# Three-product matmuls of a split-weight transformer: the low-weight pass moved to the end of each weight unit

## The chip, the cores and the metric

One core of one Trainium2 chip runs the whole program in one launch. The metric is the device time of an execution in microseconds (us). Before the change the median of three runs was 4395.71 us (4371.15 to 4398.68).

## The reference

Two blocks in float32 over 512 tokens of width 1024. The first has two layers, each with a SwiGLU feed-forward, three kinds of attention behind one input projection, an output projection and a second feed-forward. The second has four branches (forgetting attention, a gated linear recurrence, stick-breaking attention, attention to a memory), a gated mix and a feed-forward with a short convolution.

```python
def swiglu(x, w_gate, w_up, w_down):
    return (jax.nn.silu(x @ w_gate) * (x @ w_up)) @ w_down

def hybrid_layer(x, pos, ...):
    x = x + 0.5 * swiglu(rmsnorm(x, ffn1_norm), ffn1_w_gate, ffn1_w_up, ffn1_w_down)
    h = rmsnorm(x, mix_norm) @ w_in
    ...
    x = x + jnp.concatenate([o_a, o_b, o_c], axis=-1) @ w_out
    x = x + 0.5 * swiglu(rmsnorm(x, ffn2_norm), ffn2_w_gate, ffn2_w_up, ffn2_w_down)
    return x

def second_block(x, mem, ...):
    h = _rms(x, attn_norm_g[l])
    ...
    branches = jnp.stack([y_fox, y_lru, y_sb, y_mem], axis=2)
    gates = jax.nn.sigmoid(proj("gates").reshape(b, s, N_BRANCH, D_MODEL) + b_gate[l])
    projected = jnp.einsum('bsnc,ncd->bsnd', branches, w_branch[l])
    x = x + jnp.sum(gates * projected, axis=2) @ w_out[l]
    h2 = _rms(x, ffn_norm_g[l])
    gate_pre = _causal_dwconv(h2 @ w_u[:, :D_FF_2], ffn_conv_w[l], ffn_conv_b[l])
    x = x + (jax.nn.silu(gate_pre) * (h2 @ w_u[:, D_FF_2:])) @ w_down[l]
    return x
```

## The kernel before

Activations stay in SBUF, transposed, as 8 tiles of 128 features by 512 tokens. Weights come in units of 128x1024 float32 through a ring of 4 slots: SyncE loads a unit, ScalarE rounds it to its high part (fp32r), VectorE subtracts that from the raw weight to give the low part, in the place of the raw one, and TensorE uses it and frees the slot. Inputs are split in the same way into high and low tiles. Each product is the sum of three matmuls: high weight with high input, low weight with high input, high weight with low input. Before a unit TensorE waits for its low part, which comes last; then it takes the 8 sub-tiles of the unit one after the other, three matmuls each, 24 in all. In the first tile after a norm it also waits for each input tile just before its three matmuls.

Of the kernel before, what the change touches and what calls it, by code (L numbers as in the profile page):

```python
# [86 lines left out]
def build(nc, A, out):  # L87
# [123 lines left out]
    def product3(pe, bank, wh, wl, xh, xl, start, stop):  # L211
# [2 lines left out]
        pe.matmul(bank, wl, xh, start=False, stop=False)  # L214
        return pe.matmul(bank, wh, xl, start=False, stop=stop)  # L215

    def split_ready(pe, q, c):
        pe.wait_ge(w_lo, q * RING + (c + 5))

# [164 lines left out]

    def ffn_pe(pe, q, c, f, h_ready):
        def tile(qq, cc, bank, ready=None):
            split_ready(pe, qq, cc)
            for k in range(KT):
                if ready:
                    ready(k)  # L390
                last = products(pe, bank, cc, slice(k * P, (k + 1) * P), HH[:, k, :], HL[:, k, :],
                                k == 0, k == KT - 1)
            last.then_inc(w_used, 1)

        with pe.Fori(0, FT // 2) as i:
            for t in range(2):
                j = f * FT + i * 2 + t
                pe.wait_ge(silu_done, j + 1)

                tile(q + i, c + 2 * t, B[2 * t][:, :], None if t else lambda k: h_ready(pe, k))  # L400
                pe.wait_ge(gu_done, j + 1)
                tile(q + i, c + 2 * t + 1, B[2 * t + 1][:, :])
        down_pe(pe, q + FT // 2, c, f)

    def down_pe(pe, q, c, f):
        def rows(qq, cc, k, start=False, stop=False, order=range(KT)):
            split_ready(pe, qq, cc)
            for m in order:
                if start and m == 0:
                    pe.wait_ge(gu_done, f * FT + FT + 2)  # L410
                last = products(pe, B[m][:, :], cc, slice(m * P, (m + 1) * P), GH[:, k, :], GL[:, k, :],
                                start, stop)
                if stop:
                    last.then_inc(dn_done, 1)
            if stop:
                pe.drain()
                pe.sem_inc(w_used, 1)
            else:
                last.then_inc(w_used, 1)
        pe.wait_ge(gl_done, f * FT + (FT - 1 + 2))  # L420
        rows(q, c, 0, start=True, order=[4, 5, 6, 7, 0, 1, 2, 3])
        pe.wait_ge(gl_done, f * FT + (FT + 2))
        pass_wait(pe)
        with pe.Fori(0, 4) as i:
            for t in range(4):
                rows(q + i, c + 1 + t, i * 4 + (1 + t))
        for t in range(5):
            rows(q, c + 17 + t, 17 + t, stop=(t == 4))


    def g(name, kb, shape, dt=F32):
# [95 lines left out]
    def unit_starts(items, s):  # L527
        return s == 0 or items[s]["unit"] != items[s - 1]["unit"]
# [42 lines left out]
    def project_pe_parts(pe, q, c, items, p0, r0, xh, xl, ready=None, width=S, hn0=0, post_ready=None, hook=None,  # L571
# [3 lines left out]
        for s in range(len(items) + 2):  # L575
            if hook:
                hook(pe, s)
            if s < len(items):
                x = items[s]
                if unit_starts(items, s):  # L580
                    split_ready(pe, q, c + x["unit"] + x["units"] - 1)
                pe.wait_ge(pj_ev, p0 + (s + 5 - len(banks.proj)))
                for k in range(x["kt"]):
                    if ready and s == 0:
                        ready(pe, k)
                    last = product3(pe, banks.acc(s)[0:x["M"], 0:width], x["columns"](WH, c + x["unit"], k),
                                    x["columns"](WL, c + x["unit"], k), xh(k, s), xl(k, s), k == 0, k == x["kt"] - 1)
                if alone(items, s):
                    last.then_inc(w_used, 1)
                else:  # L590
                    last.then_inc(pj_mm, 1)
                if unit_ends(items, s) and not alone(items, s):
                    pe.drain()
                    pe.sem_inc(w_used, x["units"])

            if s - 2 >= 0 and s - 2 < len(items) and items[s - 2]["kind"] == "hnorm":
                rr, hn, nc_ = todo[s - 2]
                pe.wait_ge(hn_rr, hn + 1)
                pe.wait_ge(post_done, r0 + (rr + 3 - len(banks.post)))
                for t in range(width // P):  # L600
                    src = RR[:, rr % 2, t:t + 1].to_broadcast([P, P]) if nc_ == 1 else TMP[:, t * P:(t + 1) * P]
                    last = pe.transpose(banks.out(rr)[:, t * P:(t + 1) * P], src, c_block(C_ID))
                last.then_inc(post_mm, 1)

            if 1 <= s <= len(items) and items[s - 1]["kind"] not in ("copy", "skip"):
                x = items[s - 1]
                r += 1
                M, rows = x["M"], x["rows"]
                if r == 0 and post_ready:
                    post_ready(pe)  # L610
                pe.wait_ge(pj_ev, p0 + (s + 4))
                if x["kind"] == "hnorm":
                    hn = hn0 + x["hn"]
                    todo[s - 1] = (r, hn, x["nc"])
                    stat = banks.stat(x["hn"], r, width // P * x["nc"])
                    if banks.stat_bank is None:
                        pe.wait_ge(post_done, r0 + (r + 3 - len(banks.post)))
                    for t in range(width // P):
                        for n, b in enumerate(x["sq"]):
                            last = pe.matmul(stat[:, t * x["nc"]:(t + 1) * x["nc"]],  # L620
                                             SG[:, b, t * P:(t + 1) * P],
                                             IND[:, :] if x["nc"] == 2 else ONE[:, 0:1],
                                             start=(n == 0), stop=(n == len(x["sq"]) - 1))
                    last.then_inc(hn_st, 1)
                    yield
                    continue
                pe.wait_ge(post_done, r0 + (r + 3 - len(banks.post)))
                pass_wait(pe)
                bank = banks.out(r)
                if x["kind"] == "v":  # L630
                    for t in range(width // P):
                        last = pe.transpose(bank[:, t * M:(t + 1) * M], T[0:M, r % 2, t * P:(t + 1) * P],
                                            CON[0:M, C_ID, 0:M])
                else:
                    src = T[0:M, r % 2, 0:S] if x["kind"] == "rope" else x["dst"][x["rows"]] \
                        if x["dst"].shape[0] == M else x["dst"]
                    last = pe.matmul(bank[0:M, :], CON[rows, C_R32 if x["cos"] else C_R64, 0:M], src,
                                     start=True, stop=True)
                last.then_inc(post_mm, 1)
            yield  # L640
# [387 lines left out]

    def out_pe(pe, q, c, x0, ready):
        for m in range(KT):  # L1030
            split_ready(pe, q, c + m)
            if m >= 4:
                pe.wait_ge(x_done, x0 + (m - 3))
            for k in range(KT):
                if m == 0:
                    ready(pe, k)
                last = products(pe, B[m % 4][:, :], c + m, slice(k * P, (k + 1) * P), HH[:, k, :], HL[:, k, :],
                                k == 0, k == KT - 1)
            last.then_inc(w_used, 1)

    def out_dve(dve, q, c):
        dve.drain()
# [387 lines left out]
    def branch_pe(pe, c, b, ready):  # L1430
        hh, hl = h_parts()

        def tile(i, cc, bank, xh, xl):
            split_ready(pe, i, cc)
            for k in range(KT):
                last = products(pe, bank, cc, slice(k * P, (k + 1) * P), xh(k), xl(k), k == 0, k == KT - 1)
            last.then_inc(w_used, 1)

        with pe.Fori(0, KT // 2) as i:
            for t in range(2):  # L1440
# [243 lines left out]
    def lru_pe(pe, c):  # L1684
        hh, hl = h_parts()
        with pe.Fori(0, 4) as i:
            for t in range(4):
                split_ready(pe, i, c + t)
                pe.wait_ge(lx_done, i * 4 + (t + 1))
                for k in range(KT):  # L1690
                    last = products(pe, B[t][:, :], c + t, slice(k * P, (k + 1) * P), hh(k), hl(k), k == 0,
                                    k == KT - 1)
                last.then_inc(w_used, 1)
            pe.wait_ge(bd_in, i * 64 + 64)
            for t in range(2):
                pe.wait_ge(lc_done, i * 2 + (t + 1))
# [50 lines left out]
    def up2_pe(pe, c, f, h_ready):  # L1747
        hh, hl = h_parts()

        def tile(i, cc, bank, ready=None):  # L1750
            split_ready(pe, i, cc)
            for k in range(KT):
                if ready:
                    ready(k)
                last = products(pe, bank, cc, slice(k * P, (k + 1) * P), hh(k), hl(k), k == 0, k == KT - 1)
            last.then_inc(w_used, 1)
        with pe.Fori(0, FT // 2) as i:
            for t in range(2):
                j = i * 2 + t
# [344 lines left out]
```

## Time and profile before

| | |
|---|---|
| median of 3 runs | 4395.71 us (4371.15 to 4398.68) |
| profiled execution, its own time | 4399.7 us |
| its span in the profile | 4398.1 us |
| mean granted TensorE clock | 0.922 of full |
| TensorE matmul busy | 4204.7 us, 96%, 18044 matmuls |
| TensorE weight load busy (overlaps) | 3204.3 us, 73%, 18044 loads |
| VectorE, ScalarE, GpSimd busy | 1622.8 (37%), 1456.9 (33%), 255.7 us (6%) |
| low part of a unit on VectorE (line 205) | 571 times, 1289 ns each |
| high part of a unit on ScalarE (line 198) | 571 times, 1049 ns each |
| three lines of the products (213, 214, 215) | 3240 + 880 + smaller groups each |

Matmuls are pipelined, so their busy times overlap (a mean of about 0.39 us each, though they start closer together); a busy TensorE is one that always has a matmul under way. A wait is put down to the releaser that came last.

### The profile page before, as it was taken

How to read it: one execution, taken by the hardware profiler on the slowest of the kernel's cores; microseconds unless marked ns; L12 is line 12 of the kernel's file. 1: busy time of each engine (PE TensorE's matmuls, PEld its weight loads, DVE VectorE, ACT ScalarE, POOL GpSimd, SP SyncE). 2: the span in 40 equal slices, each digit the busy share in tenths (PEclk: the TensorE clock that was granted, in tenths of full speed). 3: DMA queues.
4: the chain of work that ended last, by engine and by line, in shares of the span. 5: the costliest groups of instructions: out<-in, count | busy, mean ns of one | idle time of the engine just before them, and what ended most of it. 6: DMA issues, size and time to landing. Idle time of an engine off the chain costs nothing.

```text
span 4398.1 us, 51559 instructions
## 1 busy us (share of the span) xinstructions
PE 4204.7 (96%) x18044; PEld 3204.3 (73%) x18044; DVE 1622.8 (37%) x2652; ACT 1456.9 (33%) x2370; POOL 255.7 (6%) x283
## 2 busy tenths in 40 slices
PE   8999989999999999999999989999999999789999
PEld 6887755688878887645788877766677668567888
DVE  3323564333233324753333243323232223534542
ACT  3222323332222223324322243334333452533331
POOL 1100000011001100000011000000000000100110
PEclk9999977799989999957899979978799999899999
DMA  3332310023323323200233322211112103222333
GB/s 102 96 100 93 82 42 20 25 81 96 99 73 97 99 96 88 65 16 10 67 95 97 104 80 60 69 43 34 29 55 71 43 25 87 61 72 77 95 97 99
DMA packets 494700, 312.19 MB, mean 71 GB/s; under 512 B 10545, under 2 KB 476081, under 8 KB 494289
## 3 DMA queue, kind: packets, MB, share of 16 engines
q1 hardware_dynamic: 490848, 300.76, 23.6%
q0 software_dynamic: 2544, 7.34, 0.5%
q8 instruction: 87, 1.43, 0.1%
q10 hardware_dynamic: 1152, 2.10, 0.1%
q14 instruction: 69, 0.56, 0.0%
HBM read 307.61 MB, written 2.16 MB: 70 GB/s over the span
## 4 chain that ended last, share of the span: by engine, by line
PE 73%; issue 19%; DVE 2%; ACT 2%; PEld 1%; POOL 1%; DVEq 0%; PEldq 0%; ACTq 0%; POOLq 0%
PE bank L213 19%; PE bank L214 19%; PE bank L215 19%; PE bank L917 4%; PE bank L935 4%; PE bank L924 2%; PE bank L255 1%; PE bank L1479 1%; PE bank L1485 1%; PE bank L1499 1%; PE bank L1488 1%; POOL h_lo L298 1%; PE bank L1015 0%; ACT L681 0%; PE bank L1491 0%
## 5 line engine op out<-in xcount | busy, mean ns | idle before, releaser
L213 PE MATMUL bank<-h_hi,w_hi 128*128 128x512 f32 (+3 forms) x3240 | 1300.1, 401 | 59.3 <-DVE w_lo L205 29.7
L214 PE MATMUL bank<-h_hi,w_lo 128*128 128x512 f32 (+3 forms) x3240 | 1279.7, 395 | 0.0
L215 PE MATMUL bank<-h_lo,w_hi 128*128 128x512 f32 (+3 forms) x3240 | 1277.7, 394 | 0.0
L205 DVE TENSOR_TENSOR w_lo<-w_raw,w_hi 128x1024 fp32r<-128x1024 f32 x571 | 736.1, 1289 | 1207.8 <-ACT w_hi L198 1201.7
L198 ACT ACTIVATE w_hi<-w_raw 128x1024 fp32r<-128x1024 f32 x571 | 598.3, 1049 | 594.5 <-DMA w_raw<-in_ffn_w_down 319.4
L213 PEld LDWEIGHTS bank<-h_hi,w_hi 128*128 128x128 f32 (+3 forms) x3240 | 612.4, 189 | 236.4 <-issue 34.3
L215 PEld LDWEIGHTS bank<-h_lo,w_hi 128*128 128x128 f32 (+3 forms) x3240 | 611.7, 189 | 141.2 <-issue 3.0
L214 PEld LDWEIGHTS bank<-h_hi,w_lo 128*128 128x128 f32 (+3 forms) x3240 | 613.5, 189 | 132.7 <-issue 4.0
L213 PE MATMUL bank<-g_hi,w_hi 128*128 (+1 forms) x880 | 342.3, 389 | 0.0
L214 PE MATMUL bank<-g_hi,w_lo 128*128 (+1 forms) x880 | 342.3, 389 | 0.0
L215 PE MATMUL bank<-g_lo,w_hi 128*128 (+1 forms) x880 | 342.3, 389 | 0.0
L382 POOL TENSOR_TENSOR g_lo<-gu_ring,g_hi 128x512 f32 x110 | 142.5, 1295 | 1048.3 <-ACT g_hi L356 838.6
L356 ACT ACTIVATE g_hi<-gu_ring 128x512 f32 x88 | 55.7, 633 | 424.3 <-DVE gu_ring L368 424.3
L214 PEld LDWEIGHTS bank<-g_hi,w_lo 128*128 128x128 f32 x880 | 165.2, 188 | 34.6
L215 PEld LDWEIGHTS bank<-g_lo,w_hi 128*128 128x128 f32 x880 | 165.2, 188 | 34.6
L213 PEld LDWEIGHTS bank<-g_hi,w_hi 128*128 128x128 f32 x880 | 165.2, 188 | 33.7
L255 PE MATMUL bank<-ones,s_ring 128*128 128x1 f32 x688 | 122.2, 313 | 37.5 <-ACT s_ring L240 32.5
L255 PEld LDWEIGHTS bank<-ones,s_ring 128*128 128x128 f32 x688 | 121.5, 279 | 42.4 <-ACT s_ring L240 33.9
L368 DVE TENSOR_TENSOR gu_ring<-s_ring,bank 128x512 f32<-128x512 f32 x88 | 60.6, 688 | 241.5 <-PE bank L215 241.5
L353 ACT ACTIVATE s_ring<-bank 128x512 f32<-128x512 f32 x88 | 52.7, 599 | 246.8 <-PE bank L215 246.8
L213 PE MATMUL bank<-branch_hi,w_hi 128*128 128x512 f32 x256 | 100.9, 394 | 13.2 <-POOL branch_lo L1681 13.2
L673 ACT ACTIVATE t_ring<-bank 128x512 f32<-128x512 f32 (+4 forms) x66 | 37.5, 568 | 227.2 <-PE bank L215 171.6
(314 smaller groups left out, 4032.1 us busy)
## 6 DMA issues: line engine op xcount, KB each, us to landing
w_raw<-in_w_in SPq DMA_DIRECT2D x161, 512.0 KB, 3.8
w_raw<-in_ffn_w_gate SPq DMA_DIRECT2D x88, 512.0 KB, 3.8
w_raw<-in_ffn_w_up SPq DMA_DIRECT2D x88, 512.0 KB, 3.8
w_raw<-in_ffn_w_down SPq DMA_DIRECT2D x88, 512.0 KB, 3.4
w_raw<-in_w_up SPq DMA_DIRECT2D x44, 512.0 KB, 3.8
w_raw<-in_w_branch SPq DMA_DIRECT2D x32, 512.0 KB, 3.7
w_raw<-in_w_out SPq DMA_DIRECT2D x24, 512.0 KB, 3.9
w_raw<-in_w_down SPq DMA_DIRECT2D x22, 512.0 KB, 3.5
```

What stands on the lines that cost most here:

```text
L198: act.activation(WH[:, slot(c), 0:w], RAW[:, slot(c), 0:w], ACT.Copy).then_inc(w_hi, 1)
L205: dve.tensor_tensor(WL[:, slot(c), 0:w], RAW[:, slot(c), 0:w], WH[:, slot(c), 0:w].bitcast(F32), ALU.subtract).then_inc(w_lo, 1)
L213: pe.matmul(bank, wh, xh, start=start, stop=False)
L214: pe.matmul(bank, wl, xh, start=False, stop=False)
L215: return pe.matmul(bank, wh, xl, start=False, stop=stop)
L255: last = pe.matmul(stat_bank[:, t:t + 1], SG[:, k % 2, t * P:(t + 1) * P], ONE[:, 0:1], start=(k == 0 and t == 0), stop=(k == n - 1), skip ...
L356: act.activation(GH[:, i * 2 + t, :], GU[:, t, :], ACT.Copy).then_inc(gh_done, 1)
L368: dve.tensor_tensor(GU[:, t, :], SG[:, t, :], B[2 * t + 1][:, :], ALU.mult).then_inc(gu_done, 1)
L382: pool.tensor_tensor(GL[:, i * 2 + t, :], GU[:, t, :], GH[:, i * 2 + t, :].bitcast(F32), ALU.subtract).then_inc(gl_done, 1)
L917: last = pe.matmul(at.scores(n, x["width"]), ql, kr, start=(a == 0), stop=(a == len(x["qk"]) - 1))
L924: last = pe.transpose(at.turned(m, kt * P, (kt + 1) * P), at.probs(m, S)[:, kt * P:(kt + 1) * P], c_block(C_ID))
L935: last = pe.matmul(B[bank][rows, x["i"] * P:(x["i"] + 1) * P], x["v"](kt, vc), GU[:, m % 2, kt * P:(kt + 1) * P], start=(kt == 0), stop=(k ...
```

## The change

In every weight unit but the last of each down projection and the small one of the forget gate, the 16 matmuls with the high weight (high and low input) now run first, behind a wait for the high part alone. The wait for the low part follows, and then the 8 matmuls with the low weight. The same matmuls run as before; their order and the waits differ.

```diff
+    def tile_products(pe, q, c, bank, xh, xl, ready=None):
+
+        pe.wait_ge(w_hi, q * RING + (c + 1))
+        for k in range(KT):
+            cols = slice(k * P, (k + 1) * P)
+            if ready:
+                ready(k)
+            pe.matmul(bank, WH[:, slot(c), cols], xh(k), start=(k == 0), stop=False)
+            pe.matmul(bank, WH[:, slot(c), cols], xl(k), start=False, stop=False)
+        split_ready(pe, q, c)
+        for k in range(KT):
+            last = pe.matmul(bank, WL[:, slot(c), k * P:(k + 1) * P], xh(k), start=False, stop=(k == KT - 1))
+        return last
...
     def ffn_pe(pe, q, c, f, h_ready):
         def tile(qq, cc, bank, ready=None):
-            split_ready(pe, qq, cc)
-            for k in range(KT):
-                if ready:
-                    ready(k)
-                last = products(pe, bank, cc, slice(k * P, (k + 1) * P), HH[:, k, :], HL[:, k, :],
-                                k == 0, k == KT - 1)
-            last.then_inc(w_used, 1)
+            tile_products(pe, qq, cc, bank, *h_parts(), ready).then_inc(w_used, 1)
...
     def down_pe(pe, q, c, f):
-        def rows(qq, cc, k, start=False, stop=False, order=range(KT)):
-            split_ready(pe, qq, cc)
+        def rows(qq, cc, k, start=False, order=range(KT)):
+            pe.wait_ge(w_hi, qq * RING + (cc + 1))
             for m in order:
                 if start and m == 0:
                     pe.wait_ge(gu_done, f * FT + FT + 2)
...
+                w = WH[:, slot(cc), m * P:(m + 1) * P]
+                pe.matmul(B[m][:, :], w, GH[:, k, :], start=start, stop=False)
+                pe.matmul(B[m][:, :], w, GL[:, k, :], start=False, stop=False)
+            split_ready(pe, qq, cc)
+            for m in order:
+                last = pe.matmul(B[m][:, :], WL[:, slot(cc), m * P:(m + 1) * P], GH[:, k, :], start=False, stop=False)
+            last.then_inc(w_used, 1)
...
@@ lru_pe (the recurrent stage)
-                split_ready(pe, i, c + t)
                 pe.wait_ge(lx_done, i * 4 + (t + 1))
-                for k in range(KT):
-                    last = products(pe, B[t][:, :], c + t, slice(k * P, (k + 1) * P), hh(k), hl(k), k == 0,
-                                    k == KT - 1)
-                last.then_inc(w_used, 1)
+                tile_products(pe, i, c + t, B[t][:, :], hh, hl).then_inc(w_used, 1)
```

The projections (project_pe_parts), the branch and output projections and the last up projection are rewritten in the same way.

## Rows read from the trace of the kernel before

**Rows 1.** Busy us (and count) per engine, TensorE clock, DMA, in a steady stretch.
```profile
1000.00:1200.00 200.00, 200.00 (x884) 165.62 (x883) 60.02 (x51) 53.97 (x66) 18.13 (x14) 1.00 0.32 97
```

**Rows 2.** TensorE's waits over the span: releaser, total us, times, longest us.
```profile
PE bank L213 <- DVE w_lo L205: 29.7, 3, 9.9
PE bank L213 <- DVE h_lo L273: 18.0, 8, 2.3
...
PE bank L213 <- POOL h_lo L298: 2.6, 8, 0.4
```

**Rows 3.** Timeline at the first norm and the recurrent stage: start, us, engine, line.
```profile
43.10 0.50 PE L213 MATMUL bank<-h_hi,w_hi 128*128 128x512 f32 x1 [0.33 <-POOL h_lo L298]
...
3767.39 1.06 ACT L198 ACTIVATE w_hi<-w_raw 128x1024 fp32r<-128x1024 f32 x1
...
3768.47 1.23 DVE L205 TENSOR_TENSOR w_lo<-w_raw,w_hi 128x1024 fp32r<-128x1024 f32 x1 [3.15 <-ACT w_hi L198]
...
3769.83 0.79 PE L213 MATMUL bank<-h_hi,w_hi 128*128 128x512 f32 x1 [9.92 <-DVE w_lo L205]
```

More of the change, by code:

```diff
@@ L410, in rows, with last_rows @@
                     pe.wait_ge(gu_done, f * FT + FT + 2)
[L411 to L418, printed above, removed]
-                last.then_inc(w_used, 1)
+                w = WH[:, slot(cc), m * P:(m + 1) * P]
[5 more added lines that the diff above has]
+            last.then_inc(w_used, 1)
+        def last_rows(qq, cc, k):
+            split_ready(pe, qq, cc)
+            for m in range(KT):
+                products(pe, B[m][:, :], cc, slice(m * P, (m + 1) * P), GH[:, k, :], GL[:, k, :], False, True
+                         ).then_inc(dn_done, 1)
+            pe.drain()
+            pe.sem_inc(w_used, 1)
         pe.wait_ge(gl_done, f * FT + (FT - 1 + 2))
@@ L426, in down_pe @@
                 rows(q + i, c + 1 + t, i * 4 + (1 + t))
-        for t in range(5):
-            rows(q, c + 17 + t, 17 + t, stop=(t == 4))
+        for t in range(4):
+            rows(q, c + 17 + t, 17 + t)
+        last_rows(q, c + 21, 21)
     def g(name, kb, shape, dt=F32):
@@ L579, in project_pe_parts @@
                 x = items[s]
+                last_unit = c + x["unit"] + x["units"] - 1
                 if unit_starts(items, s):
-                    split_ready(pe, q, c + x["unit"] + x["units"] - 1)
+                    pe.wait_ge(w_hi, q * RING + (last_unit + 1))
                 pe.wait_ge(pj_ev, p0 + (s + 5 - len(banks.proj)))
+                bank = banks.acc(s)[0:x["M"], 0:width]
                 for k in range(x["kt"]):
@@ L585, in project_pe_parts @@
                         ready(pe, k)
-                    last = product3(pe, banks.acc(s)[0:x["M"], 0:width], x["columns"](WH, c + x["unit"], k),
-                                    x["columns"](WL, c + x["unit"], k), xh(k, s), xl(k, s), k == 0, k == x["kt"] - 1)
+                    w = x["columns"](WH, c + x["unit"], k)
+                    pe.matmul(bank, w, xh(k, s), start=(k == 0), stop=False)
+                    pe.matmul(bank, w, xl(k, s), start=False, stop=False)
+                if unit_starts(items, s):
+                    split_ready(pe, q, last_unit)
+                for k in range(x["kt"]):
+                    last = pe.matmul(bank, x["columns"](WL, c + x["unit"], k), xh(k, s), start=False,
+                                     stop=(k == x["kt"] - 1))
                 if alone(items, s):
@@ L1030, in out_pe @@
         for m in range(KT):
-            split_ready(pe, q, c + m)
             if m >= 4:
                 pe.wait_ge(x_done, x0 + (m - 3))
-            for k in range(KT):
[L1035 to L1039, printed above, removed]
+            tile_products(pe, q, c + m, B[m % 4][:, :], *h_parts(), None if m else lambda k: ready(pe, k)
+                          ).then_inc(w_used, 1)
     def out_dve(dve, q, c):
@@ L1433, in tile @@
         def tile(i, cc, bank, xh, xl):
[L1434 to L1437, printed above, removed]
+            tile_products(pe, i, cc, bank, xh, xl).then_inc(w_used, 1)
         with pe.Fori(0, KT // 2) as i:
@@ L1687, in lru_pe @@
             for t in range(4):
-                split_ready(pe, i, c + t)
                 pe.wait_ge(lx_done, i * 4 + (t + 1))
-                for k in range(KT):
-                    last = products(pe, B[t][:, :], c + t, slice(k * P, (k + 1) * P), hh(k), hl(k), k == 0,
-                                    k == KT - 1)
-                last.then_inc(w_used, 1)
+                tile_products(pe, i, c + t, B[t][:, :], hh, hl).then_inc(w_used, 1)
             pe.wait_ge(bd_in, i * 64 + 64)
@@ L1750, in tile @@
         def tile(i, cc, bank, ready=None):
[L1751 to L1756, printed above, removed]
+            tile_products(pe, i, cc, bank, hh, hl, ready).then_inc(w_used, 1)
         with pe.Fori(0, FT // 2) as i:
```

## The prediction

> Where the change acts, TensorE's own matmul rate sets the time. In a steady stretch of 200 us TensorE is busy for all of it at full granted clock and issues 884 matmuls, one per 0.226 us, with a wait for weights at the head of each group of 24 [rows 1]. Those waits show no gap, and the change leaves the number of matmuls and weight loads alone, so the bulk should not move. A second wait in the middle of a unit should be as free as the one at its head.
>
> What can move is the waits. All time TensorE waits for a low weight comes to 29.7 us in three waits of 9.9 us [rows 2], in the recurrent stage. There the low weight is 1.23 us of VectorE work behind ScalarE, whose high weight ends only at 3768.45 [rows 3]. The new order starts one subtraction earlier, about 1.4 us a time: 3 x 1.4 = 4 us gained.
>
> Against this stands the first tile after each norm. TensorE waits about 2.2 us for the first input tile, and later once more for the last one, split by GpSimd [rows 2, 3]. Before, three matmuls follow that last tile; after, two and all eight low products, which must now come at the end: seven more at 0.226 us, 1.6 us. Some nine such consumers lose up to 14 us, likely 10, since not all are bound by the input to the end. Sum: 4396 - 4 + 10 = 4402 us.
>
> The strongest way to clearly slower: the wait in mid-unit keeps the next weight load from running ahead; at about 0.1 us for each of 571 units (my estimate) the time would be 4455 us. The opposite rival is that two neighbouring matmuls with the same weights run closer together: at 13 ns (0.226 us against 512 columns at 2.4 GHz, 0.213 us) for 4120 pairs, 54 us, it gives 4340 us; I see no reason, since each matmul still has its own load.
>
> I predict 4402 us, range 4368 to 4424; chances: faster by over 1% 0.08, within 1% 0.84, slower by over 1% 0.08.

## The result and the profile after

The changed kernel took 4401.12 us (median of 20 runs, 4379.1 to 4408.62), the kernel before 4394.22 us (20 runs, 4344.06 to 4401.82). The ratio of the runs is 1.0048, 95% interval 1.0025 to 1.0070: slower by about 21 us, between 11 and 31 us. The medians lie 6.9 us apart and the means 14.3 us (4385.85 and 4400.16 us), since the kernel before has more runs in the low tail: the slowdown is clear of noise, its size is not. All ratios in this document are of the fast runs alone; two of the thirteen runs with the new order only after the norms (4411.16 and 4416.61 us) count as slow, being over 1.5% above that kernel's fastest, and are left out of its ratio but not of its median. The profiled execution took 4402.68 us.

The page of the kernel after: busy time per engine, then groups of instructions by line (busy us, mean ns of one, idle time before them and its releaser).

```profile
span 4401.0 us, 51969 instructions
...
PE 4205.6 (96%) x18044; PEld 3199.4 (73%) x18044; DVE 1622.4 (37%) x2652; ACT 1457.0 (33%) x2370; POOL 255.7 (6%) x283
...
L224 PE MATMUL bank<-h_hi,w_hi 128*128 128x512 f32 x2336 | 925.5, 396 | 50.1 <-ACT w_hi L198 25.7
L225 PE MATMUL bank<-h_lo,w_hi 128*128 128x512 f32 x2336 | 918.4, 393 | 0.0
...
L228 PE MATMUL bank<-h_hi,w_lo 128*128 128x512 f32 x2336 | 577.0, 389 | 0.0
```

The numbers of matmuls and of weight loads are those of before, and TensorE is as busy. (A run of 8 equal matmuls that overlap counts as one busy stretch, so line 228 looks shorter than the others; it isn't faster.)

The same steady stretch as [rows 1], after:

```profile
1000.00:1200.00 200.00, 200.00 (x884) 165.62 (x883) 61.37 (x52) 54.27 (x66) 19.45 (x15) 1.00 0.32 97
```

884 matmuls in 200 us, as before: neither the wait in mid-unit nor the new neighbours change TensorE's rate. The waits of TensorE after, to set beside [rows 2]:

```profile
PE bank L224 <- ACT w_hi L198: 25.7, 3, 8.6
...
PE bank L224 <- DVE h_lo L287: 11.2, 5, 2.3
...
PE bank L605 <- DVE h_lo L287: 4.5, 2, 2.2
...
PE bank L224 <- POOL h_lo L312: 3.7, 8, 0.6
...
PE bank L605 <- POOL h_lo L312: 2.0, 5, 0.7
...
PE bank L213 <- DVE h_lo L287: 2.3, 1, 2.3
...
PE bank L213 <- POOL h_lo L312: 0.8, 2, 0.4
```

The three waits in the recurrent stage end with ScalarE's high part instead of VectorE's low part and fell from 29.7 to 25.7 us. The waits for the first input tile after a norm (VectorE) are still 11.2 + 4.5 + 2.3 = 18.0 us. Those for later tiles, split by GpSimd, rose from 2.6 to 3.7 + 2.0 + 0.8 = 6.5 us. These sums miss the main loss, which is work and not waiting. Two timelines of the first norm show it (start, us, engine, line, operation). Their first row is the norm's broadcast: four small matmuls that spread the reciprocal of the norm over the partitions, after which VectorE and GpSimd make the input tiles. Before:

```profile
32.32 1.11 PE L261 MATMUL bank<-constants,its_reciprocal 128*128 128x128 f32 x4 [0.57 <-DVE its_reciprocal L277]
...
43.67 0.39 PE L215 MATMUL bank<-h_lo,w_hi 128*128 128x512 f32 x1
43.90 0.40 PE L213 MATMUL bank<-h_hi,w_hi 128*128 128x512 f32 x1
```

After:

```profile
32.63 1.12 PE L275 MATMUL bank<-constants,its_reciprocal 128*128 128x128 f32 x4 [0.57 <-DVE its_reciprocal L291]
...
43.41 0.50 PE L224 MATMUL bank<-h_hi,w_hi 128*128 128x512 f32 x1 [0.56 <-POOL h_lo L312]
43.74 0.39 PE L225 MATMUL bank<-h_lo,w_hi 128*128 128x512 f32 x1
43.97 2.00 PE L228 MATMUL bank<-h_hi,w_lo 128*128 128x512 f32 x8
45.81 0.39 PE L224 MATMUL bank<-h_hi,w_hi 128*128 128x512 f32 x1
```

From the norm's broadcast to the 25th matmul, the first of the next unit: 43.90 - 32.32 = 11.58 us before, 45.81 - 32.63 = 13.18 us after. The last input tile arrives at the same time after the broadcast in both (43.10 - 32.32 = 10.78 us with [rows 3], and 43.41 - 32.63 = 10.78 us). Behind it stood three matmuls; now stand two and eight.

The recurrent stage after, which answers to the last rows of [rows 3]:

```profile
3771.94 1.06 ACT L198 ACTIVATE w_hi<-w_raw 128x1024 fp32r<-128x1024 f32 x1
3773.03 1.23 DVE L205 TENSOR_TENSOR w_lo<-w_raw,w_hi 128x1024 fp32r<-128x1024 f32 x1 [3.15 <-ACT w_hi L198]
...
3773.05 0.79 PE L224 MATMUL bank<-h_hi,w_hi 128*128 128x512 f32 x1 [8.58 <-ACT w_hi L198]
```

TensorE starts 3773.05 - 3771.94 = 1.11 us after ScalarE begins on the high part, where it was 3769.83 - 3767.39 = 2.44 us.

### The profile page after: what moved, and what is told of

Read it like the earlier page. It is cut to its first block, busy times and chain, and to the rows that moved or that the text cites. A ratio compares the mean times of both kernels' runs of the same rounds, so it can differ in the third digit from the quotient of the medians.

```text
span 4401.0 us, 51969 instructions
## 1 busy us (share of the span) xinstructions
PE 4205.6 (96%) x18044; PEld 3199.4 (73%) x18044; DVE 1622.4 (37%) x2652; ACT 1457.0 (33%) x2370; POOL 255.7 (6%) x283
## 4 chain that ended last, share of the span: by engine, by line
PE 67%; issue 24%; ACT 2%; PEld 2%; DVE 2%; POOL 1%; DVEq 0%; PEldq 0%; POOLq 0%; ACTq 0%; DMA 0%; SPq 0%
PE bank L228 11%; PE bank L224 11%; PE bank L225 11%; PE bank L421 3%; PE bank L424 3%; PE bank L420 3%; PE bank L941 3%; PE bank L605 3%; PE bank L606 3%; PE bank L610 3%; PE bank L959 3%; PE bank L948 1%; PE bank L1495 1%; PE bank L1501 1%; PE bank L269 1%
## 5 line engine op out<-in xcount | busy, mean ns | idle before, releaser
L224 PE MATMUL bank<-h_hi,w_hi 128*128 128x512 f32 x2336 | 925.5, 396 | 50.1 <-ACT w_hi L198 25.7
L225 PE MATMUL bank<-h_lo,w_hi 128*128 128x512 f32 x2336 | 918.4, 393 | 0.0
L228 PE MATMUL bank<-h_hi,w_lo 128*128 128x512 f32 x2336 | 577.0, 389 | 0.0
L224 PEld LDWEIGHTS bank<-h_hi,w_hi 128*128 128x128 f32 x2336 | 444.0, 190 | 164.8 <-ACT w_hi L198 26.9
L225 PEld LDWEIGHTS bank<-h_lo,w_hi 128*128 128x128 f32 x2336 | 445.2, 191 | 90.3
L605 PE MATMUL bank<-h_hi,w_hi 128*128 128x512 f32 (+3 forms) x896 | 377.7, 422 | 7.1 <-DVE h_lo L287 4.5
L606 PE MATMUL bank<-h_lo,w_hi 128*128 128x512 f32 (+3 forms) x896 | 362.2, 404 | 0.0
L605 PEld LDWEIGHTS bank<-h_hi,w_hi 128*128 128x128 f32 (+3 forms) x896 | 170.0, 190 | 82.3 <-issue 17.6
L610 PE MATMUL bank<-h_hi,w_lo 128*128 128x512 f32 (+3 forms) x896 | 221.7, 389 | 0.0
L610 PEld LDWEIGHTS bank<-h_hi,w_lo 128*128 128x128 f32 (+3 forms) x896 | 162.3, 181 | 41.1
```

The source lines that it names most:

```text
L224: pe.matmul(bank, WH[:, slot(c), cols], xh(k), start=(k == 0), stop=False)
L225: pe.matmul(bank, WH[:, slot(c), cols], xl(k), start=False, stop=False)
L228: last = pe.matmul(bank, WL[:, slot(c), k * P:(k + 1) * P], xh(k), start=False, stop=(k == KT - 1))
L605: pe.matmul(bank, w, xh(k, s), start=(k == 0), stop=False)
L606: pe.matmul(bank, w, xl(k, s), start=False, stop=False)
L610: last = pe.matmul(bank, x["columns"](WL, c + x["unit"], k), xh(k, s), start=False, stop=(k == x["kt"] - 1))
```

## The experiments

Theory A: the cost sits in the tiles that take their input as it arrives, because more matmuls stand behind the last input tile. Theory B: it is spread over all units, by the second wait in each or by the other neighbours of each weight. All three runs were compared with the same 29 runs of the kernel before (median 4390.9 us).

### The tiles that take their input as it arrives, back in the old order

```diff
@@ changed kernel, tile_products; the same for the first item of a projection
+        if ready:
+            split_ready(pe, q, c)
+            for k in range(KT):
+                ready(k)
+                last = products(pe, bank, c, slice(k * P, (k + 1) * P), xh(k), xl(k), k == 0, k == KT - 1)
+            return last
```

> The changed kernel, but the tiles that take their input as it arrives (first tile after a norm, and the first of each output projection) go back to three matmuls per input tile, with the wait for the low weight at their head. In the feed-forward loops this holds for every fourth tile, since the loop body is written once. Theory A, the loss is the seven more matmuls behind the last input tile (8 sites of about 1.6 us in the two traces, three output projections besides): the 25th weight matmul after a norm's broadcast starts 11.6 us after it again, not 13.2; the waits in the recurrent stage stay at about 25.7 us; the time is 0.995 to 1.001 of the kernel before. Theory B, the loss is spread over all units (a second wait in each, other neighbours for each weight): the time stays at about 1.004 to 1.005 of the kernel before.

Measured: 4382.83 us (12 runs), ratio 0.9992, interval 0.9957 to 1.0026. The timeline at the first norm:

```profile
32.22 1.12 PE L281 MATMUL bank<-constants,its_reciprocal 128*128 128x128 f32 x4 [0.57 <-DVE its_reciprocal L297]
...
43.01 0.51 PE L213 MATMUL bank<-h_hi,w_hi 128*128 128x512 f32 x1 [0.33 <-POOL h_lo L318]
43.35 0.40 PE L214 MATMUL bank<-h_hi,w_lo 128*128 128x512 f32 x1
43.59 0.40 PE L215 MATMUL bank<-h_lo,w_hi 128*128 128x512 f32 x1
43.82 0.39 PE L230 MATMUL bank<-h_hi,w_hi 128*128 128x512 f32 x1
```

43.82 - 32.22 = 11.60 us, as before the change, and 11.50 to 11.69 us at the six other full-width norms. The waits in the recurrent stage, as the view of waits has them:

```profile
PE bank L230 <- ACT w_hi L198: 25.7, 3, 8.6
```

They stay at 25.7 us. Of the products that the change put into the new order, 89% still have it (4038 of 4526, each of three matmuls); the others are these tiles and, since the loop body is written once, every fourth tile of the feed-forward loops. The slowdown is gone, and theory B's 1.004 lies outside the interval.

### The new order only in those tiles

```diff
@@ changed kernel, tile_products; down projection and projections alike
+        if not ready:
+            split_ready(pe, q, c)
+            for k in range(KT):
+                last = products(pe, bank, c, slice(k * P, (k + 1) * P), xh(k), xl(k), k == 0, k == KT - 1)
+            return last
```

> The opposite half alone: the kernel before, with the new order only in the tiles that take their input as it arrives (and every fourth tile of the feed-forward loops); all other tiles, the down projections and the recurrent stage keep three matmuls per sub-tile and the wait at the head. Theory A: 13.2 us after the norm's broadcast instead of 11.6, 29.7 us of waits in the recurrent stage, and 1.003 to 1.006 of the kernel before (about 13 us at the eight norms, some us at the output projections and at a later rise of the clock). Theory B: 0.999 to 1.001, and 11.6 to 13.2 only at the sites themselves.

Measured: 4401.48 us (13 runs), ratio 1.0041, interval 1.0007 to 1.0074. The first norm:

```profile
32.43 1.11 PE L280 MATMUL bank<-constants,its_reciprocal 128*128 128x128 f32 x4 [0.57 <-DVE its_reciprocal L296]
...
43.20 0.51 PE L229 MATMUL bank<-h_hi,w_hi 128*128 128x512 f32 x1 [0.55 <-POOL h_lo L317]
43.54 0.39 PE L230 MATMUL bank<-h_lo,w_hi 128*128 128x512 f32 x1
43.77 1.99 PE L233 MATMUL bank<-h_hi,w_lo 128*128 128x512 f32 x8
45.59 0.39 PE L213 MATMUL bank<-h_hi,w_hi 128*128 128x512 f32 x1
```

45.59 - 32.43 = 13.16 us. The waits in the recurrent stage are 29.5 us:

```profile
PE bank L213 <- DVE w_lo L205: 29.5, 3, 9.8
```

By its ratio this half alone brings about the whole slowdown. The interval is wide and touches theory B's upper 1.001; the sites decide, since each of the eight shows the loss here and none did in the run before.

### Seventeen matmuls behind the last input tile

```diff
@@ changed kernel, tile_products; the same for the first item of a projection
-            pe.matmul(bank, WH[:, slot(c), cols], xl(k), start=False, stop=False)
+            if not ready:
+                pe.matmul(bank, WH[:, slot(c), cols], xl(k), start=False, stop=False)
+        if ready:
+            for k in range(KT):
+                pe.matmul(bank, WH[:, slot(c), k * P:(k + 1) * P], xl(k), start=False, stop=False)
```

> The changed kernel, but in the tiles that take their input as it arrives only high weight with high input runs per input tile; high weight with low input comes for all eight tiles after that, then the low weight. Behind the last input tile stand 17 matmuls, where the kernel before has 3 and the changed one 10. Theory A: seven more at 0.227 us, so 14.8 us after the norm's broadcast (11.6, 13.2, 14.8) and 13 to 20 us more than the changed kernel, 1.007 to 1.010 of the kernel before; more than that where TensorE, idler while the inputs come, gets its full clock later. Theory B: as the changed kernel, 1.004 to 1.005.

Measured: 4422.93 us (10 runs), ratio 1.0076, interval 1.0045 to 1.0107. Timeline at the first and at the second norm:

```profile
32.28 1.12 PE L279 MATMUL bank<-constants,its_reciprocal 128*128 128x128 f32 x4 [0.57 <-DVE its_reciprocal L295]
...
43.05 0.79 PE L224 MATMUL bank<-h_hi,w_hi 128*128 128x512 f32 x1 [0.49 <-POOL h_lo L316]
43.64 2.92 PE L229 MATMUL bank<-h_lo,w_hi 128*128 128x512 f32 x8
46.39 1.99 PE L232 MATMUL bank<-h_hi,w_lo 128*128 128x512 f32 x8
48.22 0.39 PE L224 MATMUL bank<-h_hi,w_hi 128*128 128x512 f32 x1
...
425.76 0.63 PE L609 MATMUL bank<-h_hi,w_hi 128*32 128x512 f32 x1 [0.65 <-POOL h_lo L316]
426.19 3.62 PE L614 MATMUL bank<-h_lo,w_hi 128*32 128x512 f32 x8
429.60 2.79 PE L618 MATMUL bank<-h_hi,w_lo 128*32 128x512 f32 x8
```

The unit ends later again: 48.22 - 32.28 = 15.94 us at the first norm, 16.7 to 17.3 us at the other full-width ones. That is more than the 14.8 us that seven matmuls at 0.227 us would give, because TensorE is at half clock for longer. At the second norm eight matmuls start within 429.60 - 426.19 = 3.41 us, 0.426 us each, which is half clock. Busy us per engine and granted clock (the number after the five engines) over 30 us from 3.4 us before the second norm's broadcast, which starts at 411.38 us in the changed kernel and at 414.99 us in this one; the changed kernel first:

```profile
408.00:438.00 30.00, 25.95 (x100) 13.70 (x100) 14.12 (x20) 11.95 (x18) 6.66 (x7) 0.80 0.16 42
```

```profile
411.61:441.61 30.00, 24.24 (x80) 11.46 (x80) 13.17 (x19) 10.79 (x16) 5.11 (x4) 0.67 0.13 36
```

With one matmul per arriving input tile TensorE is idler while the inputs come (24.24 us busy against 25.95), and the mean granted clock falls from 0.80 to 0.67. The dose works as theory A says: three, ten and seventeen matmuls behind the last input give 11.6, 13.2 and 15.9 to 17.3 us, the last of them with the clock's share.

## Why the prediction was right

**The main cause of the slowdown.** The tile after each norm takes its eight input tiles as they arrive, and the norm, not TensorE, sets when the last one comes: at the first norm 10.78 us after its broadcast (the four small matmuls that spread its reciprocal over the partitions), both before and after the change. Before, three matmuls stood behind it. With the low-weight pass at the end, two and eight stand there, so the unit ends seven matmuls later: 13.18 us after the broadcast instead of 11.58 us. Eight norms show it in the two traces, by 1.46 to 1.83 us each and 12.8 us in all. With only these tiles put back in the old order the kernel took 4382.83 us against 4390.9 us for the kernel before, ratio 0.9992 (0.9957 to 1.0026); with only these tiles in the new order it took 4401.48 us, ratio 1.0041 (1.0007 to 1.0074). With the passes of the low input and of the low weight both put behind the last input tile, seventeen matmuls in all, it took 4422.93 us, ratio 1.0076 (1.0045 to 1.0107).

**The forecast of no change in the bulk held.** The step was that the same number of matmuls at the same rate costs the same, and that a satisfied wait in mid-unit is free. 200 us of steady work hold 884 matmuls before and after. A down projection, 528 matmuls, takes 119.45 us from the start of its first matmul to the start of its last in the kernel before and after, though after the change 21 of its 22 units have the new order and the second wait. The last 1560 matmuls, all behind the first unit after the last norm, take 353.40 us before and 353.37 us after. At full granted clock the matmuls start 0.2267 us apart in both.

The Trainium skill, page "TensorE: Matmul & The Clock Gate", section "Back-to-back issue gap", gives about 131 ns a matmul for sustained pairs of weight load and 512-column matmul, and N/2.4 + 2.5 ns, about 216 ns, for an isolated one. No trace here comes near the first, and the second is 11 ns short; the measured 226.7 ns decides.

**The rivals were empty.** The forecast's strongest way to clearly slower was a mid-unit wait that keeps the next weight load from running ahead, at some 0.1 us for each of 571 units. The way to faster was that two neighbours with the same weights would run 13 ns closer together. Neither shows in the spacing, in the 884 matmuls or in the 119.45 us. (Their sums were 2 us off: 571 x 0.1 us added to 4396 us gives 4453 us, not 4455, and 54 us taken off gives 4342 us, not 4340.)

**The loss was a little undersized.** The forecast had nine places and about 10 us of a possible 14 us, on the ground that not all would be bound by their input to the end. It was eight places and 12.8 us: the input bounds all eight to the end. Seven lose 1.46 to 1.60 us, about seven matmuls at 0.2267 us; at the eighth, the norm of the memory, the matmuls have 256 columns but run at half clock, 0.21 us each, and it loses 1.83 us. The ninth, the first norm of the second block, loses nothing (19.52 us before and 19.51 us after, from its broadcast to the matmul that follows its first consumer): that consumer is the small product of the forget gate, which kept the old order.

**The gain was rightly placed, and slightly oversized.** The forecast was 4 us in the recurrent stage, where TensorE waited three times 9.9 us for a low weight: one subtraction of VectorE at each. The waits fell from 29.7 to 25.7 us, by 1.3 us each. The stage itself gained about 3 us, read from the distance of the two traces, unit by unit: after the change the kernel was 4.7 us behind when the stage began and 1.8 us behind when it ended. The clock took the rest: behind each of the three waits matmuls start 0.43 us apart at half clock before they come to 0.23 us: 9, 6 and 13 of them before the change and 13, 11 and 10 after it. With only the tiles after the norms in the new order, this stage kept its waits (29.5 us) and its time.

**The sum.** Forecast 4396 - 4 + 10 = 4402 us; measured 4401.12 us. By the traces the terms are 12.8 - 3 = 10 us. The ratio says 21 us (11 to 31), the medians 6.9 us, and the two profiled spans differ by 2.9 us only. In the spans 7.3 us were made up in the attention of the second block: the 912 matmuls that start from 2741 to 2966 us in the trace before took 224.42 us there, at a mean granted clock of 0.89, and 217.08 us after, at 0.93. That is not the new order, since with only the tiles after the norms in the new order the same matmuls took 217.17 us. How much of the 21 us beyond the 10 us is real isn't settled: single executions differ by more, through the clock in the attention stages (last section). So the mechanism was right, but that the median came within 1 us of the forecast is luck: with the two terms as the traces have them the sum would have been 4406 us, and the median of the kernel before itself was 4394.22 us in one set of runs and 4390.9 us in another.

## What to carry to other kernels

Taking work that doesn't need the last operand ahead of the wait for it pays only where that wait binds; here it bound three times in 4400 us. Where a tile consumes inputs as they arrive, what counts is how much work stands behind the last of them, so such tiles keep all work that can be done per input with that input, and only tiles whose inputs are all there take the other order. Here even that arrangement showed no gain in its time (ratio 0.9992, 0.9957 to 1.0026), since the 3 us of the recurrent stage are below what these runs resolve. A change that leaves the rate of the bound engine alone is best priced place by place, at starts and ends of stages.

## What the runs showed of the hardware that was not expected

The granted clock of a long stretch differed between executions of nearly the same work. In the attention stage of the first layer, busy us per engine and granted clock from 790 to 840 us, first in the kernel before and then in the one with only the tiles after the norms in the new order:

```profile
790.00:840.00 50.00, 50.00 (x144) 27.55 (x143) 15.84 (x61) 15.49 (x47) 0.00 (x0) 0.50 0.00 0
```

```profile
790.00:840.00 50.00, 47.81 (x241) 31.81 (x242) 22.68 (x74) 21.74 (x60) 0.00 (x0) 1.00 0.07 22
```

One stays at half clock throughout and is shown as always busy, the other keeps the full clock. It gets 241 matmuls done instead of 144, but by the end of the window it is further on in the program; the same 143 matmuls, the first that start behind 790 us in the kernel before, took 50.23 us there and 28.39 us here, in the same order. That second execution took 4344.73 us, although the median of its kernel is 4401.48 us: against the trace of the kernel before it gained 25.6 us in this stage and 26.9 us in the same stage of the second layer. So a single profile's total says nothing here on a change of 10 us; the sites do. Of the level itself, 1.2 GHz or 2.4 GHz, the page "TensorE: Matmul & The Clock Gate" of the Trainium skill, section "Back-to-back issue gap", gives N/1.2 ns from one matmul to the next at the lower one, an estimated 427 ns for 512 columns; the trace agrees, with 0.426 us at the second norm when seventeen matmuls stand behind the last input.
